# Twelve instead of three products of constants between the last expert and the return of the experts' rows

## The chip, the cores and the metric

The kernel runs on one core of a Trainium2 chip. A core has TensorE (PE, matrix products), VectorE (DVE), ScalarE (ACT), GpSimd (POOL) and SyncE (SP), each with its own instruction stream; they wait for each other and for DMA transfers on semaphores. The metric is the device time of one execution in microseconds, lower is better; the time of a kernel is the median of its timed runs. One more execution is recorded by the profiler, and all rows below are from it. Times in rows count from the first instruction of that execution.

## The reference

One step of a decoder layer for 512 prompt tokens and 8 sample tokens of width 1024, in float32. A mixer (a gated short convolution, a convolution module and a gated delta rule) is added to `x`, then a mixture of 32 experts, each token going to two of them, and a last RMSNorm:

```python
x = x + einsum('bte,ed->btd', concatenate([y_a, y_b, y_c], -1), w_out)   # mixer
x = x + hier_moe(rms_norm(x, norm2_g), w_group, w_router, w_gate, w_up, w_down)
y = rms_norm(x, final_g)
...
def hier_moe(h, ...):
    # top-1 of 4 groups, then top-2 of the 8 experts in that group, with weights `combine`
    gate = einsum('btd,edf->btef', h, w_gate)
    up = einsum('btd,edf->btef', h, w_up)
    act = silu(gate) * up * combine[..., None]
    return einsum('btef,efd->btd', act, w_down)
```

The kernel multiplies by `combine` at the end: a token's result is `x + w1 * y1 + w2 * y2`, where `y1` and `y2` are the rows that its two experts gave. The last RMSNorm is taken of that sum.

## The kernel before, in words

The span has three parts. The mixer's projections, convolutions and delta rule take roughly the first half; the routing follows; from about 420 us the 32 experts run in 8 rounds of 4. For each expert, weights (3 MB) stream in over SP's queue, the tokens' rows are gathered and turned, and TensorE multiplies. VectorE copies each expert's result out of PSUM into `ysb` (L1804, which counts `y_ready`), and GpSimd scatters it to a table in DRAM, `expert_rows` (L1212). In that table each token has two rows, one for each of its experts.

The end of the kernel, with which the change has to do, works on five groups of tokens in the order `ORDER`: 0 is the 8 samples, 1 to 4 are the prompt's four tiles of 128 tokens. Each row of 1024 is treated in two halves: the left half is summed by VectorE, the right half by TensorE in PSUM.

- SP: loads `x` of every group back into `xf` (L653) while the last experts run, and once the last scatter is done (`moe_done`) loads the experts' rows, two transfers a group, into `yk` (L673, counted by `x_in[i]`). At the end it stores each finished group (L678).
- TensorE, in program order: the last expert's products (L2264); for each group the identity times the right half of `xf`, which opens the sum in PSUM (L2370); a wait until all 32 experts have been copied out (L2387); three products of constants, `ones` times a stretch of the constants, into PSUM bank 4, which nothing reads any more (L2388 and L2389); a wait for VectorE's diagonal matrices `dw` (L2390); and for each group a wait for its rows and the two products `dw` times `yk`, the right half of `w1 * y1` and `w2 * y2` (L2395, which counts `fin_summed`).
- ScalarE, group by group: the sum of squares of the right half from PSUM, after `fin_summed` (L1039), of the left half, after VectorE's additions (L1041), their sum (L1043) and its root (L1045).
- VectorE: the diagonal matrices (L1818), and then for i = 0 to 5 the additions of group i (`add_rows`, L1826, two a group, after the group's transfers) and the end of group i - 1 (`finish`): the reciprocal of the root (L1832) and two scalings, left and right half (L1836).

No planner sets this order: each engine's stream is written out in the code as it stands. A float32 product shows as two instructions on TensorE in the trace.

Of the kernel before, what the change touches and what calls it, by code (L numbers as in the profile page):

```python
# [123 lines left out]
def build(nc, A, R):  # L124

    with ExitStack() as ctx:
# [1719 lines left out]
        def _(pe):  # L1846
# [538 lines left out]
            large_experts(pe, large_expert)  # L2385

            pe.wait_ge(y_ready, NE)  # L2387
            for _ in range(3):  # L2388
                mm(ps[:, 4, :], ones, cst[:, C_ID:C_ID + 512], start=True, stop=True)  # L2389
            pe.wait_ge(fin_added, 2 * NT)  # L2390
            for i in range(NT):
# [28 lines left out]
```

## Time and profile before

| | before |
|---|---|
| median of 3 timed runs | 716.67 us (715.82 to 718.83) |
| profiled execution, its own time | 712.01 us |
| its span, first to last instruction | 710.2 us |
| TensorE busy | 635.3 us, 89% |
| VectorE busy | 354.7 us, 50% |
| ScalarE busy | 200.6 us, 28% |
| GpSimd busy | 127.0 us, 18% |
| TensorE's mean granted clock | 0.977 of 2.4 GHz |
| HBM read, written | 140.92 MB, 18.20 MB |

A busy share is an average over parts with different limits. For a change in one place one reads that place: which engine works there, what it waited for, and what ended last. A timeline row gives the start, the time that the row's instructions took from the first start to the last end, the engine, the line, the tiles (out <- in) and the number of instructions merged into it; in brackets stands how long the engine was idle before it, and for what. The granted clock is a share of 2.4 GHz: 1.00 is that level and 0.50 is the other one, 1.2 GHz.

### The profile page before, as it was taken

Reading aid. Unit: us, or ns where it says so; the run is one execution under the profiler, and the core shown is the slowest. Engines: PE = TensorE matmul, PEld = TensorE weight load, DVE = VectorE, ACT = ScalarE, POOL = GpSimd, SP = SyncE. Lnnn points to the kernel's source line nnn. Section 1 sums busy time; section 2 is a strip of 40 time slices with the busy share of each in tenths; the row PEclk is TensorE's granted clock in tenths of the full one; section 3 lists DMA queues with packets and bytes.
Section 4 is the critical chain, followed back from the end, with each engine's and each line's share of the span. In section 5 each row is a group of like instructions: output and inputs, shape, how many; then the busy total and the mean of one; then the engine's idle time right before and its main releaser. Section 6 shows DMA issues by size and latency. Waiting matters only on the chain.

```text
span 710.2 us, 12831 instructions
## 1 busy us (share of the span) xinstructions
PE 635.3 (89%) x4674; PEld 458.8 (65%) x4675; DVE 354.7 (50%) x705; ACT 200.6 (28%) x419; POOL 127.0 (18%) x226
## 2 busy tenths in 40 slices
PE   5998999999879899999999999789887799789894
PEld 5998999999868888984455655344443355455431
DVE  4658787889895668546755641112111111112237
ACT  6464366432412351233111201111111111102115
POOL 0010010200700010040011155222222223223110
PEclk9999999999999999999999889889999999999999
DMA  9333233323380000006941259999999999989827
GB/s 279 75 87 89 62 89 89 90 72 62 83 301 1 1 1 2 1 1 235 390 160 75 74 208 359 415 413 412 416 414 416 405 407 408 416 353 390 348 93 289
DMA packets 74792, 150.62 MB, mean 212 GB/s; under 512 B 14964, under 2 KB 51144, under 8 KB 66543
## 3 DMA queue, kind: packets, MB, share of 16 engines
q1 hardware_dynamic: 69167, 141.30, 53.8%
q0 software_dynamic: 5568, 8.54, 3.3%
q8 instruction: 38, 0.62, 0.4%
q14 instruction: 19, 0.16, 0.1%
HBM read 140.92 MB, written 18.20 MB: 224 GB/s over the span
## 4 chain that ended last, share of the span: by engine, by line
PE 63%; DMA 17%; DVE 14%; issue 3%; ACT 3%; SPq 0%; POOLq 0%; DVEq 0%; POOL 0%; ACTq 0%
PE ps L1908 17%; PE ps L2264 16%; DMA wd<-w_down 15%; PE ps L2003 7%; PE ps L2095 7%; DVE yT L1383 2%; DVE XX L1590 2%; PE ps L2216 2%; PE ps L2286 2%; PE ps L2305 1%; PE ps L2185 1%; PE ps L1857 1%; DMA yk<-expert_rows 1%; DVE wlo L1289 1%; PE ps L2346 1%
## 5 line engine op out<-in xcount | busy, mean ns | idle before, releaser
L2264 PE MATMUL ps<-gu,xT 128*64 128x256 f32 x992 | 126.6, 400 | 31.5 <-DMA wd<-w_down 25.7
L2264 PEld LDWEIGHTS ps<-gu,xT 128*64 128x64 f32 x992 | 70.3, 142 | 82.9 <-issue 37.6
L1908 PE MATMUL ps<-hhi,whi 128*128 128x256 f32 (+1 forms) x416 | 118.7, 285 | 3.6 <-DVE wlo L1289 1.8
L1908 PE MATMUL ps<-hlo,whi 128*128 128x256 f32 (+1 forms) x416 | 117.4, 282 | 0.0
L1908 PE MATMUL ps<-hhi,wlo 128*128 128x256 f32 (+1 forms) x416 | 117.3, 282 | 0.0
L1769 DVE SCALAR_TENSOR_TENSOR gact<-gth,ps 128x128 f32<-128x128 f32 x32 | 9.2, 287 | 156.3 <-ACT gth L1021 156.3
L1908 PEld LDWEIGHTS ps<-hhi,whi 128*128 128x128 f32 x416 | 78.3, 188 | 7.1 <-issue 3.6
L1908 PEld LDWEIGHTS ps<-hhi,wlo 128*128 128x128 f32 x416 | 78.4, 189 | 0.0
L1908 PEld LDWEIGHTS ps<-hlo,whi 128*128 128x128 f32 x416 | 78.2, 188 | 0.0
L2264 PE MATMUL ps<-wd,aT 128*64 128x512 f32 x248 | 59.4, 599 | 0.0
L1212 POOL DMA_INDIRECT expert_rows<-ysb,scur x32 | 32.4, 1012 | 147.3 <-DVE ysb L1804 146.4
L2095 PE MATMUL ps<-wout,yT 128*128 128x512 f32 x128 | 58.7, 599 | 0.0
L1025 ACT ACTIVATE aT<-ps 128x128 f32<-128x128 f32 x32 | 8.9, 277 | 130.3 <-PE ps L2346 130.3
L1804 DVE COPY ysb<-ps 128x512 f32<-128x512 f32 x32 | 22.1, 691 | 45.9 <-PE ps L2264 45.9
L1383 DVE SCALAR_TENSOR_TENSOR yT<-ub,parab,yT 128x512 f32<-128x512 f32 x60 | 42.3, 746 | 0.4
L1590 DVE TENSOR_TENSOR XX<-XX,ps 128x1024 f32<-128x1024 f32 (+1 forms) x24 | 26.8, 1127 | 23.9 <-PE ps L2003 23.9
L2095 PEld LDWEIGHTS ps<-wout,yT 128*128 128x128 f32 x128 | 22.9, 190 | 22.9 <-issue 22.8
L2003 PE MATMUL ps<-XX,BT 128*128 128x128 f32 x192 | 26.1, 281 | 7.2 <-DVE XX L1590 7.2
L1289 DVE TENSOR_TENSOR wlo<-wraw,whi 128x1024 fp32r<-128x1024 f32 x26 | 31.6, 1219 | 1.7 <-ACT whi L704 1.5
L1407 DVE SCALAR_TENSOR_TENSOR acc<-raw,parq,acc 128x544 f32<-128x544 f32 x36 | 28.5, 793 | 7.3 <-ACT acc L815 6.3
L896 ACT ACTIVATE t<-ps 128x512 f32<-128x512 f32 x24 | 14.3, 597 | 59.9 <-PE ps L2003 59.9
L2264 PEld LDWEIGHTS ps<-wd,aT 128*64 128x64 f32 x248 | 16.2, 136 | 22.7 <-issue 20.8
(405 smaller groups left out, 967.8 us busy)
## 6 DMA issues: line engine op xcount, KB each, us to landing
gu<-w_gate SPq DMA_DIRECT2D x31, 1024.0 KB, 11.3
gu<-w_up SPq DMA_DIRECT2D x31, 1024.0 KB, 13.5
wd<-w_down SPq DMA_DIRECT2D x31, 1024.0 KB, 16.6
wraw<-w_in SPq DMA_DIRECT2D x26, 512.0 KB, 3.8
wout<-w_out SPq DMA_DIRECT2D x1, 4096.0 KB
yk<-expert_rows SPq DMA_DIRECT2D x8, 512.0 KB, 6.7
x<-x_prompt SPq DMA_DIRECT2D x4, 512.0 KB, 6.5
s<-state_delta SPq DMA_DIRECT2D x4, 512.0 KB, 6.1
```

Of the source, the lines that this page charges most:

```text
L896: copy(t1[z][:, :, :].rearrange("p a b -> p (a b)"), ps[:, B + 2, :], ACT.Copy).then_inc(T1_ready, 1)
L1212: nc.gpsimd.indirect_dma_start(out=yd, out_offset=bass.IndirectOffsetOnAxis(ap=scur[u][:, 0:1], axis=0), in_=ysb[u][:, :], in_offset=None, ...
L1289: nc.vector.tensor_tensor(wlo[s][:, :, :], wraw[s][:, :, :], whi[s][:, :, :], ALU.subtract).then_inc(w_lo, 1)
L1383: ins = stt(out=y, in0=tap, scalar=parab[:, t, j:j + 1], in1=y, op0=ALU.mult, op1=ALU.add)
L1407: ins = stt(out=a[:, :], in0=r[:, j:j + CV], scalar=parq[:, QKV[m], j:j + 1], in1=a[:, :], op0=ALU.mult, op1=ALU.add)
L1590: tt(xx, xx, new, ALU.subtract).then_inc(X_ready, 1)
L1804: nc.vector.tensor_copy(ysb[u][:, :], ps[:, 4 + u % 2, :]).then_inc(y_ready, 1)
L1908: last = mm(ps[:, 2 * (n % 2) + half, 0:hi - lo], weights[:, c, :], h[:, c, lo:hi], start=c == 0 and j == 0, stop=c == KT - 1 and j == len ...
L2003: last = mm(ps[:, bank, i * P:(i + 1) * P], left(i), right(i), start=True, stop=True)
L2095: last = mm(ps[:, 2 * (i % 2) + half, :], yT[:, k, tokens(ORDER[i])], wout[:, k, half * 512:(half + 1) * 512], start=k == 0, stop=k == KT - 1)
L2216: mm(ps[:, 3, :], ones, cst[:, C_ID:C_ID + 512], start=True, stop=True)
L2264: last = mm(ps[g * CAP:(g + 1) * CAP, bank, 0:width], left(c), right(c, g), start=c == 0, stop=c == steps - 1)
```

## The change

The loop of products of constants behind the wait of L2387 runs twelve times instead of three. All twelve are the same product, with the same operands and into the same bank. Nothing else differs.

```diff
             large_experts(pe, large_expert)
 
             pe.wait_ge(y_ready, NE)
-            for _ in range(3):
+            for _ in range(12):
                 mm(ps[:, 4, :], ones, cst[:, C_ID:C_ID + 512], start=True, stop=True)
             pe.wait_ge(fin_added, 2 * NT)
             for i in range(NT):
```

## Rows read from the trace of the kernel before

**Rows 1.** The page's chain of what ended last, shares of the span by engine.

```profile
PE 63%; DMA 17%; DVE 14%; issue 3%; ACT 3%; SPq 0%; POOLq 0%; DVEq 0%; POOL 0%; ACTq 0%
```

**Rows 2.** The chain's end in order of time: start us, us, what held it.

```profile
683.87 2.35 DMA expert_rows<-ysb,scur
...
689.08 7.30 DMA yk<-expert_rows
...
696.41 0.77 DVE xf L1826
```

**Rows 3.** Timeline of TensorE's products, 680 to 711 us.

```profile
682.22 4.65 PE L2370 MATMUL ps<-xf,cst 8*8 8x512 f32 x10
686.71 2.74 PE L2389 MATMUL ps<-cst 128*128 128x512 f32 x6
689.41 1.87 PE L2395 MATMUL ps<-yk,dw 8*8 8x512 f32 x4
692.70 1.98 PE L2395 MATMUL ps<-yk,dw 128*128 128x512 f32 x4 [1.42 <-DMA yk<-expert_rows]
696.43 1.98 PE L2395 MATMUL ps<-yk,dw 128*128 128x512 f32 x4 [1.74 <-DMA yk<-expert_rows]
...
701.52 1.98 PE L2395 MATMUL ps<-yk,dw 128*128 128x512 f32 x4 [0.55 <-DMA yk<-expert_rows]
```

**Rows 4.** Timeline of VectorE, 680 to 711 us.

```profile
689.30 1.60 DVE L1826 SCALAR_TENSOR_TENSOR xf<-yk,wgt,xf 8x512 f32<-8x512 f32 x2 [3.33 <-DMA yk<-expert_rows]
...
694.58 0.15 DVE L1832 RECIPROCAL rstd<-ss 8x1 f32<-8x1 f32 x1 [0.29 <-ACT ss L1045]
...
695.43 0.73 DVE L1836 SCALAR_TENSOR_TENSOR xf<-ps,rstd,gfb 8x512 f32<-8x512 f32 x1
696.41 1.61 DVE L1826 SCALAR_TENSOR_TENSOR xf<-yk,wgt,xf 128x512 f32<-128x512 f32 x2 [0.24 <-DMA yk<-expert_rows]
697.93 0.15 DVE L1832 RECIPROCAL rstd<-ss 128x1 f32<-128x1 f32 x1
...
698.79 0.75 DVE L1836 SCALAR_TENSOR_TENSOR xf<-ps,rstd,gfb 128x512 f32<-128x512 f32 x1
699.45 1.60 DVE L1826 SCALAR_TENSOR_TENSOR xf<-yk,wgt,xf 128x512 f32<-128x512 f32 x2
```

**Rows 5.** Timeline of ScalarE, 680 to 711 us.

```profile
691.32 0.59 ACT L1039 ACTIVATE fsq<-ps 8x512 f32<-8x512 f32 x1 [11.03 <-PE ps L2395]
...
692.96 1.28 ACT L1045 ACT_TABLE_LOAD   x1
694.25 0.29 ACT L1045 ACTIVATE ss<-ns,epsc 8x1 f32<-8x1 f32 x1
694.78 0.60 ACT L1039 ACTIVATE fsq<-ps 128x512 f32<-128x512 f32 x1 [0.24 <-PE ps L2395]
...
696.44 0.29 ACT L1045 ACTIVATE ss<-ns,epsc 128x1 f32<-128x1 f32 x1
...
703.60 0.60 ACT L1039 ACTIVATE fsq<-ps 128x512 f32<-128x512 f32 x1 [0.58 <-PE ps L2395]
```

**Rows 6.** Line 2389's instructions: ns min/median/max, first and last start us, forms.

```profile
L2389 PE MATMUL ps<-cst x6: 592/592/592, 686.7 to 688.9; 128*128 128x512 f32 x6
```

**Rows 7.** The same product at line 2216, in the routing, the same view.

```profile
L2216 PE MATMUL ps<-cst x22: 592/592/1201, 408.5 to 421.9; 128*128 128x512 f32 x22
```

**Rows 8.** Windows: busy us of PE, PEld, DVE, ACT, POOL; granted clock, DMA, GB/s.

```profile
682.00:686.00 4.00, 4.00 (x11) 1.49 (x10) 2.60 (x11) 0.00 (x0) 1.50 (x3) 1.00 0.19 62
686.00:689.40 3.40, 3.40 (x9) 1.20 (x8) 0.10 (x1) 0.00 (x0) 0.00 (x0) 1.00 0.32 70
...
701.50:704.00 2.50, 1.98 (x4) 0.68 (x4) 2.40 (x4) 1.85 (x7) 0.00 (x0) 1.00 0.33 133
```

**Rows 9.** Windows while the experts run, the same columns.

```profile
626.00:628.00 2.00, 0.38 (x8) 0.00 (x0) 0.24 (x1) 0.00 (x0) 1.23 (x2) 1.00 0.96 389
...
630.00:632.00 2.00, 2.00 (x12) 0.83 (x8) 0.00 (x0) 0.00 (x0) 0.21 (x2) 0.50 1.00 414
```

## The prediction

> **What bounds the kernel now.** I read the page's chain of waits first, then only its end, because the change sits in the last 30 us. Over the whole span TensorE holds 63% of the chain and DMA 17% [rows 1]. That share says little here: what counts is who holds the chain after the last expert. There it names the store of the last expert's rows, ended at 686.22, then the return of the rows (`yk`), whose piece ends at 696.38, and from 696.41 on VectorE with the additions of L1826 and the scalings of L1836 [rows 2]. The products of constants, L2389, are not in it.
>
> Next comes TensorE's timeline [rows 3]. After the last expert it runs five products of the identity with `xf` (10 instructions from 682.22, two a product), then the three products of constants (6 instructions from 686.71), and at 689.41 the first sums of returned rows, those of the 8 samples. The sums of the four tiles behind them each start after a wait for their DMA, the first at 692.70, the second at 696.43 after 1.74 us, the last at 701.52 after 0.55. So TensorE comes to the samples' sums just when their rows arrive: VectorE's first addition, which waits for the same transfer, starts at 689.30 [rows 4].
>
> Then VectorE's and ScalarE's timelines [rows 4, 5]. VectorE's order is fixed: add 0, add 1, finish 0, add 2, finish 1, and so on, where 0 is the samples. A finish needs ScalarE's root, which needs TensorE's sum. From 696.41 VectorE is without a gap, one tile every 3.04 us (696.41 to 699.45). The one slack ahead of that is between finish 0 and add 2: the last scaling of the samples starts at 695.43; where nothing is waited for, the next addition starts 0.66 us after the last scaling (698.79 to 699.45), so add 2 could have started at 696.09 and started at 696.41. These 0.32 us, a wait for tile 2's rows, are all that the samples' path has in hand.
>
> **The change, part by part.** One thing is added: nine more products, so 18 more instructions of L2389 and their weight loads, behind the last expert and ahead of the first sum on the same engine. Nothing is removed or moved, no wait is added, no DMA is touched.
>
> Cost of one instruction: the group of six takes 2.74 us, its last one 0.592 [rows 3, 6]; five steps are 2.148, so one step is 0.430 us, weight load included. Eighteen steps are 7.73 us.
>
> What they push: the products run in program order, and behind them stand the twenty instructions of L2395. The first can start at 686.71 + 24 x 0.430 = 697.02 instead of 689.41. That is 7.61 and not 7.73, since TensorE stood 0.12 us for the rows after its sixth instruction.
>
> What hides them: the cover would be the return, and the samples' rows are there at 689.30, so nothing of the nine lies beside a wait of theirs. For the tiles behind them there is cover: tile 4's rows are in by 701.52 at the latest, and TensorE without waits reaches it at 697.02 + 4 x 4 x 0.430 = 703.90 (four groups of four instructions), 2.4 us later than before. But the first link counts, not the last, since ScalarE takes the tiles in order and starts with the samples.
>
> Followed link by link: samples' sum from 697.02; ScalarE's first square 1.91 later (as 689.41 to 691.32), at 698.93; its root done 3.22 later (691.32 to 694.54, with the table load of 1.28 us inside, which stays), at 702.15; VectorE's reciprocal at 702.19, last scaling of the samples at 703.04, add 2 at 703.70 instead of 696.41. The shift is now 7.29: 7.61 less the 0.32 in hand.
>
> What is late next: nothing. From there VectorE goes on at 3.04 us a tile. Tile 1's sum is done at about 700.8; ScalarE takes it at 702.2 and needs 1.95 (694.78 to 696.73), so 704.2, and VectorE wants it at 697.93 + 7.29 = 705.22. Tile 4's sum is done by 705.9; ScalarE took it at 703.60 and would at 710.9. TensorE needs 1.72 a tile against VectorE's 3.04 and never becomes the bound. The last scaling, store and close keep their lengths.
>
> Bounds: the trace has no run of 24 such instructions at this place. From below they take the step of this very line, 0.430: its granted clock is 1.00, the 2.4 GHz level [rows 8], so no step can be shorter. From above the nearest row is the same product elsewhere, whose longest instruction takes 1.201 against its usual 0.592 [rows 7], so a step of 0.87: 24 of them end at 707.6, a shift of 18.2 - 0.3 = 17.9. I take 0.430, from the nearest row, its own.
>
> Sum: 712.01 of the profiled execution + 7.29 = 719.30; span 710.2 + 7.3 = 717.5. The median of the timed runs, 716.67, lies 4.66 above the profiled execution. Carried over to it: **724.0 us**, 1.0% slower.
>
> **A rule against the trace.** TensorE's granted clock is 1.00 in the stretches from 682 to 704 us, through DMA waits of up to 1.74 us, so the sums run at 2.4 GHz with three products already [rows 8, 3]. Earlier in the same trace a thin stretch, 0.38 us of work in 626 to 628, is followed by 0.50, the 1.2 GHz level, from 630 to 632 [rows 9]. The Trainium skill ("TensorE: Matmul & The Clock Gate", section "HAM oscillation — how this bites in real kernels") says that waits for DMA between groups of products let the clock fall, and that the next group then starts at half rate. By that rule more filler products could earn time back, if the waits of the return were longer than here; the time that this gives, 720.4, is the second rival's, against 724.0 by the rows.
>
> **Rivals.**
> *The return is later in the timed runs, and covers the products.* They are 4.66 us longer than the profiled execution, and the trace can't say where. If the rows come d later, the kernel before waits d longer and the new one does not: the loss is 7.29 - d. From d = 3.7 it is under 0.5%. With all 4.66 in the return it is 716.67 + 2.63 = 719.3, not slower by what can be measured. To come out faster d would have to pass 7.29, more than there is. Against it: the return takes 15 us (686.8 to 701.5) of 710.
>
> *The clock falls in the return of the timed runs with three products and not with twelve.* At a step of 0.87 a tile's four sums take 3.49 us, longer than VectorE's 3.04. Tile 2 starts at 696.43, tile 3 at 699.92, tile 4 at 703.41; its last sum is done 3.8 later at 707.2, its root 1.95 after that, 709.2, where it was 705.55: some 3.6 late. The kernel before would carry these 3.6 and the new one not: 7.3 - 3.6 = 3.7, so 720.4. Against it: 1.00 through the whole return.
>
> *The added products run at the lower clock.* A shift of 17.9, so 734.6. For it there is only the stretch at 0.50 of before; against it TensorE is busy for all of 682 to 689.4 at 1.00 just ahead of them [rows 8].
>
> That the products are dropped, or done while the experts still run, I see no way for: they stand behind the last expert's products in order, and the three show as six instructions.
>
> **How the numbers follow.** Forecast 0.88, with a range of its own of 722 to 726 (the lower end leaves 2 us for a later return; the upper is the highest timed run, 718.83, plus 7.3). Late return of 3.7 us or more 0.05. Clock case 0.04. Added products at the lower clock 0.01. Something unseen 0.02. About 0.5% (3.6 us) is what a measurement of this kernel tells from no change. Slower by over 0.5%: the forecast, the slow products and half of the clock case, 0.91. Same: the late return, the other half and part of the unseen, 0.08. Faster 0.01. The range is 720.6 to 726.1: from just above the clock case to the highest run plus the shift.
>
> **What would show it.** In the new profile L2389 has 24 instructions, some 10.5 us from about 686.7. The first L2395 starts near 697.0, and none of the twenty waits for a transfer. ScalarE's first square starts near 698.9 with an idle time of some 18.6 us in place of 11.03. VectorE idles some 7.9 us, in place of 0.29, before the samples' reciprocal near 702.2, and then goes on at 3.04 a tile with no wait for `yk` from add 2 on. The chain names L2389 and L2395 in place of the return. I am wrong if a wait for `yk` still stands between L2389 and the first sum, if VectorE's tiles take other than 3.04, if the granted clock leaves 1.00 between 686 and 704, or if the span grows by less than 5 or more than 9 us.

## The result, and the profile after

| | before | after |
|---|---|---|
| median of the timed runs | 716.29 us (8 runs, 713.05 to 719.37) | 723.19 us (8 runs, 719.25 to 724.87) |
| ratio, 95% interval | | 1.0091, 1.0067 to 1.0114 |
| profiled execution, its own time | 712.01 us | 719.64 us |
| its span | 710.2 us | 717.9 us |

Twelve products make the kernel slower by 6.90 us in the timed runs (6.5 by the ratio, 4.8 to 8.2 by its interval). The profiled executions differ by 7.63. TensorE's stream differs in that one place and no other engine's differs at all.

TensorE's timeline after, from the identity products on, answers to [rows 3]:

```profile
682.55 4.65 PE L2370 MATMUL ps<-xf,cst 8*8 8x512 f32 x10
687.04 10.46 PE L2389 MATMUL ps<-cst 128*128 128x512 f32 x24
697.43 8.94 PE L2395 MATMUL ps<-yk,dw 8*8 8x512 f32 x20
```

There are 24 instructions of L2389 instead of 6. The twenty instructions of the sums have become one row, without a wait for a transfer between them; before, those of the four tiles stood each behind a DMA wait [rows 3]. TensorE's granted clock is 1.00 in all windows from 682 to 708 us; two of them, with the columns of [rows 8]:

```profile
685.00:690.00 5.00, 5.00 (x13) 2.17 (x12) 1.64 (x8) 0.00 (x0) 0.20 (x1) 1.00 0.29 79
...
704.00:706.00 2.00, 2.00 (x6) 0.76 (x4) 1.86 (x5) 1.47 (x5) 0.00 (x0) 1.00 0.12 16
```

VectorE's timeline after answers to [rows 4]:

```profile
689.65 1.60 DVE L1826 SCALAR_TENSOR_TENSOR xf<-yk,wgt,xf 8x512 f32<-8x512 f32 x2 [3.36 <-DMA yk<-expert_rows]
693.13 1.60 DVE L1826 SCALAR_TENSOR_TENSOR xf<-yk,wgt,xf 128x512 f32<-128x512 f32 x2 [1.88 <-DMA yk<-expert_rows]
702.61 0.15 DVE L1832 RECIPROCAL rstd<-ss 8x1 f32<-8x1 f32 x1 [7.87 <-ACT ss L1045]
...
704.12 1.59 DVE L1826 SCALAR_TENSOR_TENSOR xf<-yk,wgt,xf 128x512 f32<-128x512 f32 x2
...
707.15 1.60 DVE L1826 SCALAR_TENSOR_TENSOR xf<-yk,wgt,xf 128x512 f32<-128x512 f32 x2
...
714.09 0.75 DVE L1836 SCALAR_TENSOR_TENSOR xf<-ps,rstd,gfb 128x512 f32<-128x512 f32 x1
```

Add 1 ends, and VectorE stands 7.87 us for the samples' root, where it stood 0.29 before. From add 2 at 704.12 the tiles follow every 3.03 us as before, with no wait for rows.

ScalarE's timeline after, two rows that answer to [rows 5]:

```profile
699.35 0.59 ACT L1039 ACTIVATE fsq<-ps 8x512 f32<-8x512 f32 x1 [18.72 <-PE ps L2395]
...
702.28 0.29 ACT L1045 ACTIVATE ss<-ns,epsc 8x1 f32<-8x1 f32 x1
```

The chain of what ended last, after, in its order of time (start us, us, what); it answers to [rows 2]:

```profile
687.20 10.30 PE ps L2389 x24
697.50 1.82 PE ps L2395 x4
...
702.28 0.30 ACT ss L1045
...
702.79 1.40 DVE xf L1836 x2
704.19 0.67 DVE xf L1826
```

The return of the rows is gone from the chain. The products of constants stand in its place.

**A measure for the experiments.** Executions differ by some us in the stream of weights before this place: the last expert ended at 682.2 us in one and at 690.7 in another. So the *tail* is read in each profile: from the first identity product (L2370) to the start of VectorE's last scaling, which before is this row:

```profile
706.46 0.74 DVE L1836 SCALAR_TENSOR_TENSOR xf<-ps,rstd,gfb 128x512 f32<-128x512 f32 x1
```

Before, the tail is 706.46 - 682.22 = 24.24 us; after it is 714.09 - 682.55 = 31.54, which is 7.30 more. Of the rest of the spans' difference, 0.33 us (682.55 - 682.22) lies ahead of the tail. The samples' rows are there, by VectorE's first addition, 7.08 us into the tail before and 7.10 after.

### The profile page after: what moved, and what is told of

It is laid out like the page before. It is cut to its first block, busy times and chain, and to the rows that moved or that the text cites. A ratio compares the mean times of both kernels' runs of the same rounds, so it can differ in the third digit from the quotient of the medians.

```text
span 717.9 us, 12867 instructions
## 1 busy us (share of the span) xinstructions
PE 640.1 (89%) x4692; PEld 461.1 (64%) x4693; DVE 354.7 (49%) x705; ACT 201.2 (28%) x419; POOL 127.6 (18%) x226
## 4 chain that ended last, share of the span: by engine, by line
PE 63%; DMA 17%; DVE 14%; ACT 3%; issue 3%; POOLq 0%; DVEq 0%; POOL 0%; ACTq 0%
PE ps L1908 16%; DMA wd<-w_down 16%; PE ps L2264 15%; PE ps L2003 7%; PE ps L2095 6%; DVE yT L1383 2%; DVE XX L1590 2%; PE ps L2216 2%; PE ps L2389 1%; PE ps L2286 1%; PE ps L2305 1%; PE ps L2185 1%; PE ps L1857 1%; DVE xf L1836 1%; DVE wlo L1289 1%
## 5 line engine op out<-in xcount | busy, mean ns | idle before, releaser
L2264 PE MATMUL ps<-gu,xT 128*64 128x256 f32 x992 | 124.3, 395 | 33.7 <-DMA wd<-w_down 30.8
```

What stands on the lines that cost most here:

```text
L2264: last = mm(ps[g * CAP:(g + 1) * CAP, bank, 0:width], left(c), right(c, g), start=c == 0, stop=c == steps - 1)
```

## The experiments

Each edit is made to the kernel before, unless it says twelve. A tail is from one profiled execution. A time ratio compares the timed runs with those of the kernel before; its 95% interval stands in parentheses, and times worked out from it follow. Lines added above a row shift its number by 1 or 3 in some experiments; L2399 and L2400 are added products.

**No products, twenty-one, seven.**

```diff
-            for _ in range(3):
+            for _ in range(0):      # and 21, and 7, in kernels of their own
```

> Twenty-one products, eighteen more than before and nine more than in the changed kernel. Theory A: no cover is left, so the nine cost 18 x 0.43 = 7.74 us over the changed kernel; first sum at about 705.2 on the clock of the kernel before, VectorE's end 15.0 us later than before, time about 731.5. Theory C (a return that is later in the timed runs, or the clock, had hidden part): the second nine cost clearly more than the first nine in the timed runs, more than 2 us apart.

> Seven products, four more than before. Theory A: 8 x 0.43 = 3.44, less the 0.12 and 0.32 us in hand: VectorE's end 27.2 us after TensorE's identity products begin, 3.0 us over the kernel before. Theory C (late rows hide part): less than that by what the rows are later than 7.1 us after those products.

Measured: seven, tail 711.34 - 684.10 = 27.24, 3.00 over before, time ratio 1.0038 (1.0018 to 1.0058), 2.7 us. Twenty-one, tail 724.45 - 685.18 = 39.27, 15.03 over before and 7.73 over twelve; time ratio 1.0169 (1.0116 to 1.0222), 12.1 us (8.3 to 15.9). The products and the last scaling, with seven and then with twenty-one:

```profile
688.58 6.17 PE L2389 MATMUL ps<-cst 128*128 128x512 f32 x14
...
711.34 0.74 DVE L1836 SCALAR_TENSOR_TENSOR xf<-ps,rstd,gfb 128x512 f32<-128x512 f32 x1
```

```profile
689.67 18.19 PE L2389 MATMUL ps<-cst 128*128 128x512 f32 x42
...
724.45 0.75 DVE L1836 SCALAR_TENSOR_TENSOR xf<-ps,rstd,gfb 128x512 f32<-128x512 f32 x1
```

From seven on each product costs its two steps of 0.43 in the tail, with nothing lost and nothing hidden. The times agree within their intervals but can't tell 12 from 15.

> No products of constants between the last expert and the sums. Theory A (the products stand ahead of the samples' sum in TensorE's order, and only what comes later than the samples' rows costs time): the rows landed at 689.3 us in the kernel before, its three products ended at 689.3, so without them TensorE waits some 2.6 us for the rows and the sum starts at 689.3: time and end of VectorE unchanged within 0.2 us. Theory B (TensorE's time at this place counts in full): 2.6 us less than before. Theory C (the products hold the clock): the granted clock falls from 1.00 within the return and the sums take steps of 0.87 us in place of 0.43, up to 3.6 us more.

> No products of constants, once more, since the rows came 1.85 us later after the last expert in the execution profiled first, and the clock was at 0.50 in the sums. Theory A: with rows 7.1 us after TensorE's identity products begin, as in the kernel before, VectorE's end lies 24.2 us after them. Theory C: the clock falls to 0.50 again, also without late rows, and VectorE's end comes up to 3.6 us later.

Measured: this is where the expectation failed. The tail was 716.73 - 689.17 = 27.56, 3.32 longer than before, and the second time 715.60 - 690.73 = 24.87, 0.63 longer. The time ratio is 1.0019 (0.9984 to 1.0053). TensorE's rows, from the first execution:

```profile
698.21 3.56 PE L2395 MATMUL ps<-yk,dw 8*8 8x512 f32 x4 [4.39 <-DMA yk<-expert_rows]
702.40 10.14 PE L2395 MATMUL ps<-yk,dw 128*128 128x512 f32 x16 [0.62 <-DMA yk<-expert_rows]
```

Windows of the same execution (busy us of PE, PEld, DVE, ACT, POOL, then granted clock, DMA share, GB/s):

```profile
697.00:698.00 1.00, 0.00 (x0) 0.00 (x0) 0.00 (x0) 0.00 (x0) 0.00 (x0) 1.00 0.63 164
698.00:699.00 1.00, 0.79 (x1) 0.12 (x2) 0.78 (x2) 0.00 (x0) 0.00 (x0) 0.62 0.93 348
699.00:700.00 1.00, 1.00 (x3) 0.25 (x2) 0.70 (x1) 0.00 (x0) 0.00 (x0) 0.50 1.10 340
...
707.00:708.00 1.00, 1.00 (x3) 0.48 (x2) 0.90 (x2) 0.94 (x4) 0.00 (x0) 0.50 1.03 418
708.00:709.00 1.00, 1.00 (x3) 0.26 (x3) 0.88 (x3) 0.23 (x1) 0.00 (x0) 0.76 0.70 279
```

Two things came together. The rows were 1.85 us later in the tail (698.10 - 689.17 = 8.93), because the last scatter, one piece of the chain, took longer; TensorE's products have no part in that:

```profile
690.83 4.17 DMA expert_rows<-ysb,scur
```

It took 2.35 in [rows 2]. And TensorE, idle for 4.39 us, went to 0.50, the 1.2 GHz level, just as the rows came. The samples' sums took 3.56 us where they took 1.87, and from their start to VectorE's reciprocal it was 705.08 - 698.21 = 6.87 in place of 5.17. In the second execution the rows were on time (697.84 - 690.73 = 7.11), TensorE waited 2.58 us, and the clock fell after the samples' sums, so that tile 1's root came late:

```profile
698.00:700.00 2.00, 1.83 (x4) 0.20 (x4) 1.32 (x2) 0.14 (x1) 0.00 (x0) 1.00 1.02 375
700.00:702.00 2.00, 0.73 (x1) 0.50 (x2) 0.75 (x1) 1.95 (x6) 0.00 (x0) 0.60 1.00 317
702.00:704.00 2.00, 2.00 (x4) 0.67 (x2) 1.60 (x4) 1.07 (x2) 0.00 (x0) 0.50 1.00 389
```

So without the products the clock fell in both executions; in the profile before, with three, it stayed at 1.00 through the sums. In the time of the kernel this isn't resolved.

**The nine products behind the samples' sum, or behind all sums.**

```diff
                 last.then_inc(fin_summed, 1)
+                if i == 0:              # in the other kernel: i == 4
+                    for _ in range(9):
+                        mm(ps[:, 4, :], ones, cst[:, C_ID:C_ID + 512], start=True, stop=True)
```

> Three products as before, and nine more behind the samples' sum, ahead of the first tile's. Theory A: the samples finish as before (last scaling at 695.4), tile 1's sum starts at 691.13 + 18 x 0.43 = 698.9 in place of 692.7, its root is done at 702.85, VectorE takes it 4.9 us late and keeps 3.04 us a tile: end 4.9 us later, time about 721.2. Theory B (nine products cost 7.3 wherever they stand ahead of the last sum): 7.3.

> Three products as before, and nine more behind the last tile's sum, so TensorE does the same work as in the changed kernel. Theory A: no sum waits, VectorE's end is unchanged; TensorE ends at 711.1 us, after the last store at 709.5, so the span grows by 1.1 to 1.6 us and by no more. Theory B: 7.3.

Measured: behind the samples' sum, tail 716.73 - 687.46 = 29.27, 5.03 over before (time ratio 1.0102, 1.0055 to 1.0149, too wide to tell 5 from 7.3). The sums of the tiles come as one group behind the products, and VectorE waits for tile 1's root and not for the samples' (timelines of TensorE, then of VectorE):

```profile
694.67 1.87 PE L2395 MATMUL ps<-yk,dw 8*8 8x512 f32 x4
696.47 7.99 PE L2399 MATMUL ps<-cst 128*128 128x512 f32 x18
704.30 7.03 PE L2395 MATMUL ps<-yk,dw 128*128 128x512 f32 x16
```

```profile
699.83 0.15 DVE L1832 RECIPROCAL rstd<-ss 8x1 f32<-8x1 f32 x1 [0.29 <-ACT ss L1045]
...
708.26 0.16 DVE L1832 RECIPROCAL rstd<-ss 128x1 f32<-128x1 f32 x1 [5.33 <-ACT ss L1045]
```

Behind all sums: tail 710.92 - 687.08 = 23.84, 0.40 shorter than before, as tile 2's rows came a little earlier. The span from the tail's start is 715.9 - 687.08 = 28.82 against 710.2 - 682.22 = 27.98: 0.84 more, by TensorE's own end, a little under the 1.1 to 1.6 expected. Time ratio 1.0032 (1.0000 to 1.0064). The same eighteen instructions cost 7.3, 5.0 or 0.8 us by their place, in one profile each. What counts is which sum stands behind them; TensorE's busy time does not.

Up to the last sum this kernel's streams are those of the kernel before, so the profile is a second one of that part. The clock stayed at 1.00 here too (TensorE's rows, then windows):

```profile
697.52 1.98 PE L2395 MATMUL ps<-yk,dw 128*128 128x512 f32 x4 [1.37 <-DMA yk<-expert_rows]
700.81 1.98 PE L2395 MATMUL ps<-yk,dw 128*128 128x512 f32 x4 [1.31 <-DMA yk<-expert_rows]
```

```profile
696.00:698.00 2.00, 0.63 (x2) 0.30 (x2) 0.50 (x1) 1.76 (x6) 0.00 (x0) 1.00 0.98 301
700.00:702.00 2.00, 1.19 (x3) 0.68 (x4) 1.90 (x4) 1.49 (x6) 0.00 (x0) 1.00 1.01 408
```

**The table load out of the samples' chain, with twelve and with three products.**

```diff
             large_experts(act, large_expert)
+            copy(ns[:, 15, 0:1], epsc[:, :], ACT.Sqrt, bias=epsc[:, :])
```

> Twelve products, and ScalarE takes one root of a constant column behind its last expert, so that its table load of 1.28 us lies in the wait for the samples' sum. Theory A (the samples' chain of sum, square, root, scaling is what is late): ScalarE's samples' root comes 1.28 us earlier, add 2 and VectorE's end too: 6.0 us over the kernel before in place of 7.3. Theory D (VectorE is held by TensorE's later tiles, not by the samples): no gain, 7.3.

Measured: tail 717.50 - 687.25 = 30.25, 1.29 less than with twelve alone. The load moved to 686.23, and the samples' reciprocal comes 706.02 - 702.13 = 3.89 us after the start of their sum, in place of 702.61 - 697.43 = 5.18:

```profile
686.23 1.28 ACT L1032 ACT_TABLE_LOAD   x1 [0.91 <-issue]
...
706.02 0.15 DVE L1833 RECIPROCAL rstd<-ss 8x1 f32<-8x1 f32 x1 [6.31 <-ACT ss L1046]
```

The samples' chain is what is late. The time ratio, 1.0094 (1.0065 to 1.0122), can't resolve 1.3 us.

> Three products, and the same early root of a constant column. Theory A: the samples' chain has 0.32 us in hand and the tile 2 rows set VectorE's start at 696.41: samples' reciprocal 1.28 us earlier, VectorE's end unchanged within 0.1 us. Theory D or a samples-bound end: 1.28 us less.

> Three products and the early root of a constant column, once more, since the first tile's rows came 1.9 us later in the execution profiled first. Theory A: samples' reciprocal 1.28 us earlier against the samples' rows (4.0 us after VectorE's first addition in place of 5.28, unless add 1 stands before it), VectorE's end set by tile 2's rows as before: 24.2 us after TensorE's identity products begin. Theory D: 1.28 us less, 22.9.

Measured: inconclusive on what it was made for. Tails 713.28 - 686.61 = 26.67 and 715.40 - 690.03 = 25.37, 2.43 and 1.13 over before; time ratio 1.0005 (0.9983 to 1.0027). In both the samples' rows were on time (7.14, 7.11) but tile 1's came 12.32 and 11.01 us into the tail, not 10.46. Add 1 stood in front of the samples' reciprocal, so the early root gained nothing; behind add 2 VectorE then waited 1.26 and 1.27 us for tile 1's root. And here the clock fell with three products, within waits for tile 1's rows of 3.21 us in the first execution and 1.93 us in the second (the second's TensorE row, then windows):

```profile
701.06 9.89 PE L2396 MATMUL ps<-yk,dw 128*128 128x512 f32 x16 [1.93 <-DMA yk<-expert_rows]
```

```profile
698.00:700.00 2.00, 1.13 (x3) 0.08 (x1) 0.74 (x1) 0.84 (x3) 0.00 (x0) 0.95 0.98 354
700.00:702.00 2.00, 0.94 (x1) 0.50 (x2) 0.86 (x2) 1.04 (x4) 0.00 (x0) 0.50 0.99 346
```

**The return delayed, with three and with twelve products.**

```diff
             sp.wait_ge(moe_done, 1)
+            for u in range(3):
+                sp.dma_start(wd[u][:, :, :], w_down[u]).then_inc(ident_in, 16)
+            sp.wait_ge(ident_in, 64)
```

> Three products; SyncE loads 3 MB of weights that nothing reads and waits for them before it issues the return of the rows, so the rows come later by some d (at the 412 GB/s of the weight stream 7.6 us, and about 2 for a transfer's latency: 9 to 10). Theory A: the end is later by d, TensorE waits d before the samples' sum; clock and steps as before. Theory C: the clock falls to 0.50 in the wait, the first sums take steps of 0.87 us, the end is later by d and up to 3.6 us.

> Twelve products and the same delay d of the return. Theory A: the products end at 697.0, ahead of the rows at about 699, and cost nothing: same end as with three products and the delay, within 0.3 us. Theory C: the clock stays at 1.00 while the kernel with three loses it, so this one is faster than that by up to 3.6 us. Theory B: 7.3 us more than with three.

Measured: d = 10.76 (samples' rows at 706.02 - 688.18 = 17.84 against 7.08), a little over the 9 to 10 expected. Tails: three products 724.48 - 688.18 = 36.30, which is 12.06 over before, so d and 1.3 more; twelve 723.73 - 688.25 = 35.48, 0.82 less than three. Of the 0.82, 0.22 is rows (705.87 - 688.25 = 17.62). Time ratios 1.0173 (1.0128 to 1.0217) and 1.0146 (1.0109 to 1.0182) are not apart. With a late return the nine products cost nothing. The remaining 0.6 goes with the clock: from the start of the samples' sum to VectorE's reciprocal it is 713.00 - 706.13 = 6.87 us with three and 712.26 - 705.98 = 6.28 with twelve. With three the clock is at the lower level through all of the samples' sums; with twelve it falls as they begin, after 2.78 us of idle time. First three:

```profile
705.00:706.00 1.00, 0.00 (x0) 0.00 (x0) 0.00 (x0) 0.00 (x0) 0.00 (x0) 0.50 0.56 156
706.00:707.00 1.00, 0.87 (x2) 0.17 (x3) 0.86 (x2) 0.00 (x0) 0.00 (x0) 0.50 0.95 381
```

And twelve:

```profile
705.00:706.00 1.00, 0.02 (x1) 0.05 (x2) 0.13 (x1) 0.00 (x0) 0.00 (x0) 1.00 0.74 123
706.00:707.00 1.00, 1.00 (x2) 0.15 (x3) 0.88 (x2) 0.00 (x0) 0.00 (x0) 0.80 0.99 393
707.00:708.00 1.00, 1.00 (x3) 0.13 (x1) 0.47 (x1) 0.00 (x0) 0.00 (x0) 0.50 1.04 426
```

**Products where TensorE waits.** The early root as above, and:

```diff
                 last.then_inc(fin_summed, 1)
+                if i < 2:
+                    for _ in range(2):
+                        mm(ps[:, 4, :], ones, cst[:, C_ID:C_ID + 512], start=True, stop=True)
```

> Three products ahead of the samples' sum as before, two more behind it and two behind the first tile's sum, where TensorE waits for rows, and the early root of a constant column on ScalarE. Theory A: with rows at the pace of the profile before, tile 1's sum starts at 692.85 in place of 692.70 and tile 2's at its rows; ScalarE and VectorE have 1 us in hand there, so VectorE's end is unchanged within 0.2 us. Theory C (in some executions the rows come late enough for the clock to fall in the return, as seen with zero products): the clock stays at 1.00 through waits of 2 to 4 us, so the median is lower by up to 1 us, 0.1%. Theory B: four more products cost 3.4 us.

Measured: tail 714.20 - 690.17 = 24.03, 0.21 less than before, with tile 2's rows 0.20 earlier in it (13.99 against 14.19). Four more products cost nothing there:

```profile
697.38 1.87 PE L2396 MATMUL ps<-yk,dw 8*8 8x512 f32 x4
699.18 1.98 PE L2400 MATMUL ps<-cst 128*128 128x512 f32 x4
701.00 1.88 PE L2396 MATMUL ps<-yk,dw 128*128 128x512 f32 x4
702.72 1.88 PE L2400 MATMUL ps<-cst 128*128 128x512 f32 x4
704.44 1.88 PE L2396 MATMUL ps<-yk,dw 128*128 128x512 f32 x4
```

```profile
700.00:702.00 2.00, 2.00 (x6) 0.89 (x5) 1.29 (x2) 1.17 (x4) 0.00 (x0) 1.00 0.91 356
```

The clock stays at 1.00 through its return. Time ratio 0.9989 (0.9963 to 1.0015): no difference that can be measured, so it isn't shown to beat the kernel before.

## Why the prediction was right

It said 724.0 us, 1.0% slower; measured are 723.19 and 0.91%. By its steps:

- *The step of 0.430 us, 24 of them.* Right: 10.46 us for the group, 592 ns the last, so 23 steps of 0.429. Seven and twenty-one products lie on the same line.
- *First sum at 697.02.* 697.43, in an execution whose tail began 0.33 later: 0.08 off.
- *Samples' chain, 7.61 less 0.32 in hand, 7.29.* The tail grew by 7.30. That it is the samples' chain, the early table load shows: 1.29 us came back for a load of 1.28. That 0.12 and 0.32 are all there was in hand, seven products show: 3.00 for 3.44.
- *Nothing late behind it, 3.04 a tile.* Right: no row of TensorE or VectorE waits for `yk` from add 2 on. With the products behind the samples' sum, the shift was 5.03 where the same way of reckoning gave 4.9.
- *Carried over to the median.* 6.90 against 7.29, inside the interval of 4.8 to 8.2. Whether the missing 0.4 is real can't be told. The 4.66 us from profile to median was taken as fixed; by the medians above it is 4.28 before and 3.55 after, and no run shows why it differs.

Two of its rivals turned out to be mechanisms that exist, though neither decided. A late return does cover the products: delayed by 10.8 us, twelve cost no more than three. In the twelve executions profiled without that delay, the samples' rows came 7.08 to 7.14 us into the tail eleven times and 8.93 once, so in these profiles the cover was there once; the timed runs don't show it.

The clock was judged from one execution, and there the prediction claimed too much: that the sums run at 2.4 GHz with three products already, so that the change buys no clock. In the kernel before as profiled that holds. But in both executions with zero products and both with three and the early root it fell to 0.50 during the return, in or right at the end of waits for rows of 1.44 to 4.39 us. In the four with seven, twelve (with and without the early root) and twenty-one products ahead of the sums, it was 1.00 throughout. The Trainium skill ("TensorE: Matmul & The Clock Gate", section "HAM oscillation — how this bites in real kernels") says that waits for DMA between groups of products let the clock fall. The traces agree in those four executions, whose tails were 0.63 to 3.32 us over before, later rows included. In two others the clock did not fall: with three products and no early root, in the profile before and in that with nine products behind all sums, waits of 1.31 to 1.74 us left it at 1.00. As far as these few profiles go, more products do save the clock, by taking up the waits, but the most that a tail with a fallen clock lost, 3.32 us with late rows, is less than the 7.30 that twelve products cost. How often the unchanged kernel loses its clock in timed runs stays open. Whether the early root had a part in the two falls with three products was not separated either. Late rows don't explain the second of the two: the clock was at 0.50 from 700.00 on, and at the pace of the profile before, tile 1's rows would have come at 690.03 + 10.46 = 700.49.

## What to carry to other kernels

In these runs, work that only fills time cost nothing up to the moment the awaited data landed, and its full length from there, if it stood ahead of the first link of the chain behind it. That link was the smallest group, 8 samples, because ScalarE and VectorE take the groups in that order. So size a filler by the arrival of the first group, and put into the later waits only what fits there: two products in each cost nothing, nine in the first of them cost 5.0 us. Read the clock and the arrival in more than one execution before saying that a filler is idle.

## What the runs showed that was not expected

TensorE's clock fell to the 1.2 GHz level within pauses of 1.44 us (zero products, second execution) and 1.93 us (three and the early root, second execution), both behind the sums of the 8 samples. In the profile before, pauses of 1.42 and 1.74 us left it at 1.00. The last expert's scatter took 2.35 us in one execution and 4.17 in another, of kernels whose GpSimd streams are the same, and the return started that much later.
